# Head loops in half units, and an input stage that projects block 0 while the modulation lands

## The chip, the cores and the metric

The kernel runs on the 8 cores of one Trainium2 chip, each of which computes one of the 8 samples; the cores exchange nothing. The time is that of the slowest core in device microseconds. Engines are called PE (matmul), DVE (vector), ACT (activation), POOL and SP; SP only issues DMAs here.

## The reference, cut to what matters

```python
sh, sc, gt = split(silu(c) @ w_mod + b_mod, 3)          # same for c_ctx
hx = rms_norm(x, norm_g) * (1 + sc) + sh                # 2048 x 1024; hc: 256 x 1024 from ctx
q, k, v, z_a, u, v_g, z_b, g_a, g_b = split_columns(hx @ w_in)
s_f, s_b = context_states(hc @ w_k, hc @ w_v, lg_f, lg_b)      # 4 heads of 256
q, k = axial_rope(q / 16), axial_rope(k)
ret = retention_scan(q, k, v, lg_f, s_f, True) + reversed retention_scan(..., lg_b, s_b, False)
y_a = head_group_norm(ret) * silu(z_a)
y_b = gelu(u) * (ws @ layer_norm(gelu(v_g)) + bs) * silu(z_b)  # chunks of 128 tokens
merged = sigmoid(g_a) * (y_a @ w_proj_a) + sigmoid(g_b) * (y_b @ w_proj_b)
out = rms_norm(x + gt * (merged @ w_out), final_norm_g)
```

The retention scan goes over 16 chunks of 128 tokens: a state of 256 x 256 per head and direction is scaled and gets k^T v of each chunk.

## The kernel before, in words

Everything is written out by hand, engine by engine; each engine runs its list in order and waits on semaphores. hxT is hx transposed, 1024 features in 8 slices (kt) by 2048 tokens in 4 blocks (b) of 512, in bf16.

**Input stage** (`pe_start`, `act_start`, `dve_start`, `pool_start`, `sp_start`). SP loads x tiles of 128 tokens into four buffers, ACT squares and sums them (`act_stat`), DVE scales them to bf16 (`dve_xb`), PE transposes them (`pe_xtr`), DVE and ACT apply the modulation and write hxT (`dve_hx`, `act_hx`). The modulation comes from `pe_mod`: piece j of w_mod (wm, 12 pieces, loaded and cast to bf16 by POOL's queue into four buffers) gives the scale and shift of slice j, for j below 8; pieces 8 to 11 give the output gate. `act_decays` makes the decay tables out of rowA and cmat. Then head 0's k, q and v are projected: `pe_pair` makes one block of k or q (16 matmuls of 512 columns), `pe_v` half a block of v, `pe_ctx` those of the context tokens. DVE multiplies k and q with the rope tables (`dve_rope`, four products a unit), POOL adds them (`pool_rope`). A DMA transpose makes kn from k (`sp_ktr`).

**Head loops**, heads 0 to 3. `pe_back` goes over the chunks backward: `pe_kvb` makes k^T v of a chunk (2 matmuls), DVE updates the backward state S (`dve_sb`), ACT keeps a bf16 copy Tb. Between them stand the eight z groups. `pe_forward` goes forward in blocks of four chunks: `pe_scores`, then for each chunk `pe_kvf` (the forward state; `dve_sf`, bf16 copy Sf by `act_sf`), one unit of the next head's projection, and `pe_o`, the chunk's output from PT, qfb (q times decays, made by POOL in `pool_qfb`), Sf and Tb. `dve_bn` and `act_norm` normalise the output into ynb, `sp_ytr` transposes a block of it into yT by DMA, and `dve_ya` multiplies it into yaT, which holds silu(z). In head 3 the units are groups of u (`pe_u`).

**Gate and merge**, from 492 us: the rest of u, v_g with layer norm, z_b and the mixing, then the merge and the output projection.

The kernel's PSUM has eight banks ps0 to ps7. Banks 0 to 3 serve the projection units, 4 and 5 the outputs, 6 and 7 the states and scores; in the input stage 4 to 7 take the transposes.

## Time and profile before

| what | value |
|---|---|
| median of 3 runs (range) | 930.47 us (928.25 to 931.35) |
| the profiled execution | 927.51 us |
| its span on the slowest core, 0 | 926.4 us |
| spans of the 8 cores | 909.8 to 926.4 us |
| mean granted PE clock, core 0 | 0.976 |
| PE busy | 805.8 us, 87% |
| DVE, ACT, POOL busy | 449.2, 403.6, 326.7 us |

All rows are of core 0. "Busy" counts instructions, a wait counts as idle time of the engine. Granted clock 1.00 is 2.4 GHz. "releaser" names the instruction or transfer whose end freed the engine, as far as semaphores show it.

### The profile page before, as it was taken

How to read it: one execution, taken by the hardware profiler on the slowest of the kernel's cores; microseconds unless marked ns; L12 is line 12 of the kernel's file. 1: busy time of each engine (PE TensorE's matmuls, PEld its weight loads, DVE VectorE, ACT ScalarE, POOL GpSimd, SP SyncE). 2: the span in 40 equal slices, each digit the busy share in tenths (PEclk: the TensorE clock that was granted, in tenths of full speed). 3: DMA queues.
4: the chain of work that ended last, by engine and by line, in shares of the span. 5: the costliest groups of instructions: out<-in, count | busy, mean ns of one | idle time of the engine just before them, and what ended most of it. 6: DMA issues, size and time to landing. Idle time of an engine off the chain costs nothing.

```text
span 926.4 us, 14812 instructions; the slowest of 8 cores (909.8 to 926.4 us)
## 1 busy us (share of the span) xinstructions
PE 805.8 (87%) x4601; PEld 430.4 (46%) x4672; DVE 449.2 (48%) x755; ACT 403.6 (44%) x880; POOL 326.7 (35%) x409
## 2 busy tenths in 40 slices
PE   1156789989789888988889999999999999999997
PEld 1133465556356634564444544444444444444443
DVE  1223376676568656776562244688221121121477
ACT  3452447565655566566754366422211111111344
POOL 1213132475046514561682032566333332121100
PEclk9997799999899989999999999999999999999999
DMA  8999324111411141124504500400133420221386
GB/s 174 193 173 214 109 66 78 39 35 25 80 35 45 25 81 35 36 46 92 103 13 105 108 30 1 92 1 1 47 74 86 123 50 11 46 46 46 135 276 225
DMA packets 51164, 74.11 MB, mean 80 GB/s; under 512 B 36496, under 2 KB 36752, under 8 KB 49680
## 3 DMA queue, kind: packets, MB, share of 16 engines
q0 software_dynamic: 5904, 29.66, 18.1%
q1 hardware_dynamic: 45040, 43.24, 16.9%
q8 instruction: 40, 0.66, 0.3%
q14 instruction: 36, 0.29, 0.1%
q10 hardware_dynamic: 144, 0.26, 0.1%
HBM read 86.03 MB, written 8.39 MB: 102 GB/s over the span
## 4 chain that ended last, share of the span: by engine, by line
PE 69%; DMA 10%; DVE 6%; issue 6%; ACT 5%; POOL 3%; SPq 0%; DVEq 0%; ACTq 0%; POOLq 0%
PE ps L342 65%; DMA sb_rope<-rope 5%; DMA sb_yT<-sb_ynb 3%; DMA sb_xs<-x 2%; DVE sb_S L1095 1%; DVE sb_rtmp L1049 1%; ACT sb_junk L722 1%; PE ps L489 1%; POOL sb_qfb L1333 1%; POOL sb_qfb L1331 1%; PE ps L527 1%; DVE sb_S L1108 1%; PE ps L672 1%; DVE sb_xb L1002 1%; ACT sb_ynb L842 1%
## 5 line engine op out<-in xcount | busy, mean ns | idle before, releaser
L342 PE MATMUL ps<-sb_hxT,sb_wh 128*128 128x512 bf16 x744 | 182.0, 397 | 15.7 <-DVE sb_rtmp L1049 9.3
L342 PEld LDWEIGHTS ps<-sb_hxT,sb_wh 128*128 128x128 bf16 x768 | 77.2, 101 | 101.4 <-issue 28.5
L342 PE MATMUL ps<-sb_hxT,sb_w4s 128*128 128x512 bf16 x502 | 115.0, 379 | 0.6
L1269 DVE TENSOR_TENSOR sb_sga<-ps,sb_sga 128x512 f32<-128x512 f32 x32 | 22.1, 692 | 174.5 <-ACT sb_sgb L965 174.5
L964 ACT ACTIVATE sb_sga<-ps 128x512 f32<-128x512 f32 x32 | 19.1, 597 | 178.2 <-PE ps L342 178.2
L1446 POOL TENSOR_TENSOR sb_mT<-sb_sga,sb_sgb 128x512 bf16<-128x512 f32 x32 | 40.5, 1264 | 154.6 <-DVE sb_sgb L1270 154.6
L1317 POOL TENSOR_TENSOR sb_k<-sb_rtmp 128x512 bf16<-128x512 f32 x32 | 40.8, 1297 | 131.1 <-DVE sb_rtmp L1049 131.1
L342 PEld LDWEIGHTS ps<-sb_hxT,sb_w4s 128*128 128x128 bf16 x512 | 50.0, 98 | 60.4 <-issue 0.2
L1048 DVE TENSOR_TENSOR sb_rtmp<-ps,sb_rope 128x512 f32<-128x512 f32 x64 | 43.9, 686 | 59.5 <-PE ps L342 45.9
L342 PE MATMUL ps<-sb_wh,sb_hxT 128*128 128x256 bf16 x512 | 62.0, 277 | 0.0
L342 PE MATMUL ps<-sb_hxT,sb_wZ 128*128 128x512 bf16 x249 | 59.7, 379 | 1.7 <-ACT sb_szb L955 0.6
L342 PE MATMUL ps<-sb_yaT,sb_w4s 128*128 128x512 bf16 x250 | 60.0, 379 | 0.3
L342 PE MATMUL ps<-sb_hxT,sb_wU 128*128 128x512 bf16 x248 | 56.9, 379 | 0.4
L1095 DVE SCALAR_TENSOR_TENSOR sb_S<-sb_S,sb_gC,ps 128x512 f32<-128x512 f32 x60 | 44.8, 747 | 25.1 <-PE ps L489 15.2
L1108 DVE SCALAR_TENSOR_TENSOR sb_S<-sb_S,sb_gC,ps 128x512 f32<-128x512 f32 x60 | 44.6, 744 | 22.8 <-PE ps L527 17.5
L342 PE MATMUL ps<-sb_woutb,sb_mT 128*128 128x512 bf16 x251 | 55.2, 379 | 0.3
L342 PE MATMUL ps<-sb_wV,sb_hxT 128*128 128x512 bf16 x250 | 54.9, 379 | 0.3
L342 PEld LDWEIGHTS ps<-sb_wh,sb_hxT 128*128 128x128 bf16 x512 | 50.8, 99 | 6.7
L796 ACT ACTIVATE sb_Tb<-sb_S 128x512 bf16<-128x512 f32 x64 | 39.4, 628 | 26.0 <-DVE sb_S L1095 21.8
L1333 POOL TENSOR_TENSOR sb_qfb<-sb_q,sb_qdec 128x256 bf16<-128x256 bf16 x64 | 46.1, 720 | 0.0
L1331 POOL TENSOR_TENSOR sb_qfb<-sb_q,sb_qdec 128x256 bf16<-128x256 bf16 x64 | 43.5, 680 | 6.0 <-PE ps L342 6.0
L819 ACT ACTIVATE sb_Sf<-sb_S 128x512 bf16<-128x512 f32 x64 | 39.8, 621 | 9.0 <-DVE sb_S L1108 9.0
(150 smaller groups left out, 1322.9 us busy)
## 6 DMA issues: line engine op xcount, KB each, us to landing
sb_xs<-x SPq DMA_DIRECT2D x32, 512.0 KB, 6.3
sb_wh<-wh POOLq DMA_DIRECT2D x16, 512.0 KB, 8.5
sb_w4s<-w POOLq DMA_DIRECT2D x8, 1024.0 KB, 8.4
y<-sb_xs SPq DMA_DIRECT2D x15, 512.0 KB, 3.1
sb_wm<-wm POOLq DMA_DIRECT2D x12, 512.0 KB, 20.0
sb_wst<-wout SPq DMA_DIRECT2D x8, 512.0 KB, 6.2
sb_rope<-rope SPq DMA_DIRECT2D x4, 512.0 KB, 39.0
sb_wU<-wB POOLq DMA_DIRECT2D x1, 2048.0 KB, 13.7
```

The source lines that it names most:

```text
L342: last = pe.matmul(out, l, r, start=(i == 0), stop=(i == len(pairs) - 1))
L796: act.activation(out=Tb[:, c, :, :], in_=S32[:, 1, cur, :, :], func=AF.Copy).then_inc(tb_done.sem, 1)
L819: act.activation(out=Sf[c % 2][:], in_=S32[:, 0, c % 2, :, :], func=AF.Copy).then_inc(sf_done.sem, 1)
L964: act.activation(out=sga[n % 2][:], in_=ps[base][:], func=AF.Sigmoid)
L1048: dve.tensor_tensor(out=rt[:, 0, :], in0=ps[bank][:], in1=(cs, sn)[f], op=ALU.mult)
L1095: dve.scalar_tensor_tensor(out=S32[:, 1, 1 - cur, :, :], in0=S32[:, 1, cur, :, :], scalar=gC[:, 4 + h:5 + h], in1=ps[6 + (c + 1) % 2][:].r ...
L1108: dve.scalar_tensor_tensor(out=S32[:, 0, 1 - cur, :, :], in0=S32[:, 0, cur, :, :], scalar=gC[:, h:h + 1], in1=ps[6][:].rearrange("p (a b) ...
L1269: dve.tensor_tensor(out=sga[n % 2][:], in0=ps[base + 2][:], in1=sga[n % 2][:], op=ALU.mult)
L1317: pool.tensor_tensor(out=dst[:, f, :], in0=rt[:, 0, :], in1=rt[:, 1, :], op=(ALU.subtract, ALU.add)[f]).then_inc(rope_add.sem, 1)
L1331: pool.tensor_tensor(out=qfb[c % 3][:, 0, :, :], in0=q, in1=qdec[:, h, 0, :].unsqueeze(1).broadcast_to([128, 2, 128]), op=ALU.mult)
L1333: pool.tensor_tensor(out=qfb[c % 3][:, 1, :, :], in0=q, in1=qdec[:, h, 1, :].unsqueeze(1).broadcast_to([128, 2, 128]), op=ALU.mult).then_i ...
L1446: pool.tensor_tensor(out=mT[:, dtile, tb * 512:(tb + 1) * 512], in0=sga[n % 2][:], in1=sgb[n % 2][:], op=ALU.add).then_inc(m_done.sem, 1)
```

## The change

What it does:

- Input stage. x tiles 0 to 7 have eight buffers and are issued at once; wm has eight buffers. `pe_xtk` transposes slice kt of all eight tiles, `dve_hx0` or `act_hx0` (even or odd kt) modulates its 1024 tokens, and `pe_first` adds this slice to three pairs at once: k and q of block 0 and k of block 1, in banks 0 to 5. POOL's queue loads wh pieces 1 and 0 and wm piece 0 first, the next seven after x tile 5, wm 8 to 11 and wh piece 3 after rope work on block 2. The rope tables (4 x 512 KB) are no longer loaded: a table of 64 columns (ropec) is, and `act_rope` expands it. The decays are made head by head between hx0 slices. From block 2 on ACT modulates six slices, DVE two.
- Head loops. z, u and the next head's units are cut in halves (four matmuls of 512 columns or eight of 256); `pe_part` numbers those of a head 0 to 51. Backward steps have one half each, the last three already parts 0 to 2 of the next head; forward chunks have three.
- Orders of DVE, ACT and POOL go with that. dve_ya of block 3 goes from the backward steps to the end of the next head's first forward block, dve_ya of blocks 0 and 1 one block later, kb ahead of the state copies; one norm is moved ahead of the second ctx copy; qfb is made in another order.
- `dve_masks2` goes to the end of the input stage. The bias and gate rows (`pe_rows`) go from the start of the v_g loop into its step 10.

```diff
+    def pe_xtk(pe, kt):
+        if kt == 0:
+            pe.wait_ge(d_ident.sem, d_ident[0])
+        for t in range(8):
+            if kt == 0:
+                pe.wait_ge(xb_done.sem, xb_done[t])
+            last = pe.transpose(psb(6)[:, t * 128:(t + 1) * 128], xb[t][:, kt * 128:(kt + 1) * 128], ident[:])
+        last.then_inc(xtk_done.sem, 1)
...
+    def pe_first(pe, kt):
+        src = hxd_done if kt in hx_dve[0] else hxa_done
+        pe.wait_ge(src.sem, src[0, kt])
+        if kt < 7:
+            pe_xtk(pe, kt + 1)
+        for b, s in ((0, "k"), (0, "q"), (1, "k")):
+            w = 1 if s == "k" else 0
+            if kt == 0 and b == 0:
+                pe.wait_ge(d_wh[w].sem, d_wh[w][0])
+            for half in range(2):
+                last = pe.matmul(ps[pair_bank(0, b, s) + half][:], wh[:, w, kt, half * 128:(half + 1) * 128],
+                                 hxT[:, kt, b * 512:(b + 1) * 512], start=(kt == 0), stop=(kt == 7))
+            if kt == 7:
+                last.then_inc(qk_mm.sem, 1)
...
-        pe_z(pe, h, 0)
+        pe_z(pe, h, 0, 0)
+        pe_z(pe, h, 0, 1)
         pe_s0(pe, h, 1)
         pe_s0(pe, h, 0)
-        pe_z(pe, h, 1)
+        pe_z(pe, h, 1, 0)
+        pe_z(pe, h, 1, 1)
         for c in range(NT - 1, 0, -1):
             pe_kvb(pe, h, c)
-            if c % 2 == 0 and c >= 4:
-                pe_z(pe, h, 2 + (NT - 2 - c) // 2)
+            if c >= 4:
+                pe_z(pe, h, 2 + (NT - 1 - c) // 2, (NT - 1 - c) % 2)
+            elif h < H - 1:
+                pe_part(pe, h + 1, 3 - c)
+            else:
+                pe_u(pe, 3 - c)
...
+        pe_mod(pe, 0)
+        pe_xtk(pe, 0)
+        for kt in range(8):
+            if kt < 7:
+                pe_mod(pe, kt + 1)
+            pe_first(pe, kt)
+        pe_pair0(pe, 1, "q")
+        pe_v0(pe, 0)
+        pe_v0(pe, 1)
...
-        pe_kvf(pe, h, c)
-        pe_pair(pe, n, b, "k")
-        pe_o(pe, h, c)
-        pe_kvf(pe, h, c + 1)
-        pe_pair(pe, n, b, "q")
-        pe_o(pe, h, c + 1)
-        pe_kvf(pe, h, c + 2)
-        pe_v(pe, n, b, 0)
-        pe_o(pe, h, c + 2)
-        pe_kvf(pe, h, c + 3)
-        pe_v(pe, n, b, 1)
-        if b == 3:
-            pe_ctx(pe, n, 0)
-        pe_o(pe, h, c + 3)
-        if b == 3:
-            pe_ctx(pe, n, 1)
+        for c in range(4 * b, 4 * b + 4):
+            pe_kvf(pe, h, c)
+            for p in range(3):
+                pe_part(pe, h + 1, 3 + 3 * c + p)
+            if c == NT - 1:
+                pe_part(pe, h + 1, 51)
+            pe_o(pe, h, c)
...
+    def act_rope(act, b):
+        if b == 0:
+            act.wait_ge(d_rope.sem, d_rope[0])
+        out = rope[:, :, b * 512:(b + 1) * 512].rearrange("p a (r c) -> p a r c", c=64)
+        act.activation(out=out[0:64], in_=ropec[0:64, :, 8 * b:8 * b + 8].unsqueeze(3).broadcast_to([64, 2, 8, 64]),
+                       func=AF.Copy)
+        act.activation(out=out[64:128], in_=ropec[64:128, :, :].unsqueeze(2).broadcast_to([64, 2, 8, 64]),
+                       func=AF.Copy).then_inc(rope_set.sem, 1)
...
-        act_hx(act, 0)
-        act_hx(act, 1)
-        act_decays(act)
+        act_hx0(act, 1)
+        act_lg(act)
+        for b in blocks:
+            act_rope(act, b)
+            if b > 0:
+                act_hx0(act, 2 * b + 1)
+            act_decays(act, b)
+        for t in range(8, 12):
+            act_stat(act, t)
...
+        dve_ab(dve, 0)
+        dve_hx0(dve, 0)
+        dve_ab(dve, 1)
+        dve_ab(dve, 2)
+        dve_hx0(dve, 2)
         dve_masks(dve)
-        for s in "kq":
-            for b in range(2):
-                dve_rope(dve, 0, b, s)
-        for t in range(8, 12):
-            dve_xb(dve, t)
+        dve_ab(dve, 3)
+        dve_ab(dve, 4)
+        dve_hx0(dve, 4)
+        dve_ab(dve, 5)
+        dve_ab(dve, 6)
+        dve_hx0(dve, 6)
+        dve_ab(dve, 7)
+        dve_rope(dve, 0, 0, "k")
+        dve_rope(dve, 0, 0, "q")
+        dve_xb(dve, 8)
+        dve_xb(dve, 9)
+        dve_rope(dve, 0, 1, "k")
+        dve_xb(dve, 10)
+        dve_rope(dve, 0, 1, "q")
+        dve_xb(dve, 11)
...
+        dve_kb(dve, h, 3)
+        dve_kb(dve, h, 2)
+        if h > 0:
             dve_ya(dve, h - 1, 2)
         dve_s0(dve, h, 1)
         dve_s0(dve, h, 0)
-        dve_kb(dve, h, 3)
-        dve_kb(dve, h, 2)
         for c in range(NT - 1, 0, -1):
             dve_sb(dve, h, c)
             if c in (11, 7):
                 dve_kb(dve, h, (c - 7) // 4)
-            if c == 12 and h > 0:
-                dve_ya(dve, h - 1, 3)
...
+        if b > 0:
+            dve_bn(dve, h, c - 1)
         dve_pt(dve, h, b)
         dve_sf(dve, h, c)
-        if b > 0:
-            dve_bn(dve, h, c - 1)
         dve_rope(dve, n, b, "k")
         dve_sf(dve, h, c + 1)
         dve_bn(dve, h, c)
-        dve_rope(dve, n, b, "q")
+        dve_rope_half(dve, n, b, "q", 0)
+        dve_sf(dve, h, c + 2)
+        dve_rope_half(dve, n, b, "q", 1)
         dve_bn(dve, h, c + 1)
-        dve_sf(dve, h, c + 2)
+        dve_bn(dve, h, c + 2)
         dve_sf(dve, h, c + 3)
-        dve_bn(dve, h, c + 2)
-        if 0 < b < 3:
-            dve_ya(dve, h, b - 1)
+        if b == 0 and h > 0:
+            dve_ya(dve, h - 1, 3)
+        elif b >= 2:
+            dve_ya(dve, h, b - 2)
...
+        pool_wh(pool, 0, 1)
+        pool_wh(pool, 0, 0)
+        pool_wm(pool, 0)
         pool.memset(ss[:], 0.0).then_inc(ss_set.sem, 1)
         pool.memset(mhalf[:], -0.5).then_inc(mhalf_set.sem, 1)
-        for j in range(4, 8):
+        pool.wait_ge(d_xs[5].sem, d_xs[5][5])
+        for j in range(1, 8):
             pool_wm(pool, j)
-        for s in (1, 0, 2):
-            pool_wh(pool, 0, s)
-        for j in range(8, 10):
-            pool_wm(pool, j)
-        pool_wh(pool, 0, 3)
-        for j in range(10, 12):
-            pool_wm(pool, j)
-        for s in "kq":
-            for b in range(2):
-                pool_rope(pool, 0, b, s)
-        for b in (2, 3):
+        pool_wh(pool, 0, 2)
+        for b in range(2):
             for s in "kq":
                 pool_rope(pool, 0, b, s)
+        pool_rope(pool, 0, 2, "k")
+        pool_rope(pool, 0, 2, "q")
+        pool_wh(pool, 0, 3)
+        for j in range(8, 12):
+            pool_wm(pool, j)
+        pool_rope(pool, 0, 3, "k")
+        pool_rope(pool, 0, 3, "q")
...
+        for c in range(3):
...
-        if b > 0:
-            pool_qfb(pool, h, c + 1)
         pool_rope(pool, n, b, "k")
-        pool_qfb(pool, h, c + 2)
         pool_qfb(pool, h, c + 3)
+        if b < 3:
+            pool_qfb(pool, h, c + 4)
         pool_rope(pool, n, b, "q")
         if b < 3:
-            pool_qfb(pool, h, c + 4)
+            pool_qfb(pool, h, c + 5)
+            pool_qfb(pool, h, c + 6)
...
+        sp.dma_start(out=ropec[:], in_=ropec_d).then_inc(d_rope.sem, 16)
         for t in range(8):
             sp_x(sp, t)
+        sp.dma_start(out=cmat[:], in_=cmat_d).then_inc(d_dec.sem, 16)
         sp.dma_start(out=rowA[:], in_=rowA_d.partition_broadcast(128)).then_inc(d_dec.sem, 16)
-        sp.dma_start(out=cmat[:], in_=cmat_d).then_inc(d_dec.sem, 16)
-        sp_rope(sp, 0)
-        sp_rope(sp, 1)
-        sp.wait_ge(mod_mm.sem, mod_mm[7])
+        sp.wait_ge(mod_mm.sem, mod_mm[5])
         for t in range(8, 12):
             sp_x(sp, t)
-        sp_rope(sp, 2)
-        sp_rope(sp, 3)
         sp_ktr(sp, 0, 0)
+        for t in range(12, 16):
+            sp_x(sp, t)
         sp_ktr(sp, 0, 1)
-        for t in range(12, 18):
+        for t in range(16, 18):
```

PE at the program's start, before: a tile is transposed whole, then a modulation product (sb_wm), each for itself.

```order
L378 MATMUL ps<-sb_ident,sb_xb 128x128 [waits barrier_Pool_Activation_PE_DVE_SP_release,d_ident,xb_done]
L378 MATMUL ps<-sb_ident,sb_xb 128x128 x7
L342 MATMUL ps<-sb_sc,sb_wm 128x2 [waits sc_done,d_wm0]
L342 MATMUL ps<-sb_sc,sb_wm 128x2 x15
L378 MATMUL ps<-sb_ident,sb_xb 128x128 [waits xb_done]
L378 MATMUL ps<-sb_ident,sb_xb 128x128 x7
L342 MATMUL ps<-sb_sc,sb_wm 128x2 [waits d_wm1]
L342 MATMUL ps<-sb_sc,sb_wm 128x2 x15
L378 MATMUL ps<-sb_ident,sb_xb 128x128 [waits xb_done]
L378 MATMUL ps<-sb_ident,sb_xb 128x128 x7
L342 MATMUL ps<-sb_sc,sb_wm 128x2 [waits d_wm2,ab_done]
L342 MATMUL ps<-sb_sc,sb_wm 128x2 x15
```


PE there after the change (`pe_xtk` is L384, `pe_first` L435):

```order
L351 MATMUL ps<-sb_sc,sb_wm 128x2 [waits barrier_Pool_Activation_PE_DVE_SP_release,sc_done,d_wm0]
L384 MATMUL ps<-sb_ident,sb_xb 128x128 [waits d_ident,xb_done]
L384 MATMUL ps<-sb_ident,sb_xb 128x128 [waits xb_done] x7
L351 MATMUL ps<-sb_sc,sb_wm 128x2 [waits d_wm1,ab_done]
L384 MATMUL ps<-sb_ident,sb_xb 128x128 [waits hxd_done]
L384 MATMUL ps<-sb_ident,sb_xb 128x128 x7
L435 MATMUL ps<-sb_hxT,sb_wh 128x512 [waits d_wh1]
L435 MATMUL ps<-sb_hxT,sb_wh 128x512
L435 MATMUL ps<-sb_hxT,sb_wh 128x512 [waits d_wh0]
L435 MATMUL ps<-sb_hxT,sb_wh 128x512 x3
L351 MATMUL ps<-sb_sc,sb_wm 128x2 [waits d_wm2,ab_done]
```


The matmuls on hxT and wh have moved in between the modulation products.

DVE at the turn from head 0 to head 1, before, from the yaT product of block 2 on:

```order
L1140 SCALAR_TENSOR_TENSOR sb_yaT<-sb_yT,sb_colv,sb_yaT 128x512 [waits z_out,d_yT0]
L1140 SCALAR_TENSOR_TENSOR sb_yaT<-sb_yT,sb_colv,sb_yaT 128x512
L1074 COPY sb_S<-ps 128x512 [waits cst_mm,tb_done]
L1074 COPY sb_S<-ps 128x512 [waits cst_mm,sf_done]
L1084 TENSOR_SCALAR sb_kS<-sb_kn,sb_kdec 128x1024 [waits d_kn3,kvf_mm]
L1084 TENSOR_SCALAR sb_kS<-sb_kn,sb_kdec 128x1024 [waits d_kn2,kvf_mm]
L1095 SCALAR_TENSOR_TENSOR sb_S<-sb_S,sb_gC,ps 128x512 [waits kvb_mm,s0_done]
L1095 SCALAR_TENSOR_TENSOR sb_S<-sb_S,sb_gC,ps 128x512 [waits kvb_mm,sb_done,tb_done] x3
L1140 SCALAR_TENSOR_TENSOR sb_yaT<-sb_yT,sb_colv,sb_yaT 128x512 [waits z_out,d_yT1]
L1140 SCALAR_TENSOR_TENSOR sb_yaT<-sb_yT,sb_colv,sb_yaT 128x512
L1095 SCALAR_TENSOR_TENSOR sb_S<-sb_S,sb_gC,ps 128x512 [waits kvb_mm,sb_done,tb_done]
```


DVE there after the change, from the last normalisation on:

```order
L1247 BN_STATS sb_gst<-ps 128x6 [waits o_mm]
L1253 BN_AGGR sb_gmv<-sb_gst 128x2 [waits bns_done,gnm_done]
L1206 TENSOR_SCALAR sb_kS<-sb_kn,sb_kdec 128x1024 [waits d_kn3,kvf_mm]
L1206 TENSOR_SCALAR sb_kS<-sb_kn,sb_kdec 128x1024 [waits d_kn2,kvf_mm]
L1262 SCALAR_TENSOR_TENSOR sb_yaT<-sb_yT,sb_colv,sb_yaT 128x512 [waits z_out,d_yT0]
L1262 SCALAR_TENSOR_TENSOR sb_yaT<-sb_yT,sb_colv,sb_yaT 128x512
L1196 COPY sb_S<-ps 128x512 [waits cst_mm,tb_done]
L1196 COPY sb_S<-ps 128x512 [waits cst_mm,sf_done]
L1217 SCALAR_TENSOR_TENSOR sb_S<-sb_S,sb_gC,ps 128x512 [waits kvb_mm,s0_done]
L1217 SCALAR_TENSOR_TENSOR sb_S<-sb_S,sb_gC,ps 128x512 [waits kvb_mm,sb_done,tb_done] x4
L1206 TENSOR_SCALAR sb_kS<-sb_kn,sb_kdec 128x1024 [waits d_kn1,kvb_mm]
L1217 SCALAR_TENSOR_TENSOR sb_S<-sb_S,sb_gC,ps 128x512 [waits kvb_mm,sb_done,tb_done] x4
```


The kS scalings have moved ahead of the state copies (COPY), and the second yaT product is gone from the state updates.

PE in head 0's backward steps, before, from z group 1 on (rows that repeat are left out):

```order
L489 MATMUL ps6<-sb_v3,sb_kS1 128x256 [waits kb_out,v_out,s0_done]
L489 MATMUL ps7<-sb_v3,sb_kS1 128x256 [waits s0_done]
L342 MATMUL ps2<-sb_hxT,sb_wh 128x512 [waits ctx_out]
L342 MATMUL ps2<-sb_hxT,sb_wh 128x512 x7
L489 MATMUL ps6<-sb_v3,sb_kS1 128x256 [waits sb_done]
L489 MATMUL ps7<-sb_v3,sb_kS1 128x256 [waits sb_done]
L342 MATMUL ps3<-sb_hxT,sb_wh 128x512 [waits ctx_out]
```


PE there after the change, from the first kvb:

```order
L572 MATMUL ps6<-sb_v3,sb_kS1 128x256 [waits kb_out,v_out,s0_done]
L555 MATMUL ps0<-sb_hxT,sb_wh 128x512 [waits ctx_out]
L555 MATMUL ps0<-sb_hxT,sb_wh 128x512 x3
L572 MATMUL ps7<-sb_v3,sb_kS1 128x256 [waits s0_done]
L555 MATMUL ps0<-sb_hxT,sb_wh 128x512 x4
L572 MATMUL ps6<-sb_v3,sb_kS1 128x256 [waits sb_done]
L555 MATMUL ps1<-sb_hxT,sb_wh 128x512 [waits ctx_out]
L555 MATMUL ps1<-sb_hxT,sb_wh 128x512 x3
L572 MATMUL ps7<-sb_v3,sb_kS1 128x256 [waits sb_done]
L555 MATMUL ps1<-sb_hxT,sb_wh 128x512 x4
```


A z group of eight matmuls has become two of four, one behind each kvb.

## Rows read from the trace of the kernel before

**Rows 1.** The page's part 1: busy us (share), instructions of each engine

```profile
PE 805.8 (87%) x4601; PEld 430.4 (46%) x4672; DVE 449.2 (48%) x755; ACT 403.6 (44%) x880; POOL 326.7 (35%) x409
```

**Rows 2.** Stretches: each engine's busy us, granted clock, DMA share, GB/s

```profile
0.00:141.00 141.00, 74.80 (x621) 48.38 (x627) 49.99 (x102) 59.50 (x152) 32.11 (x42) 0.90 0.76 153
141.00:492.00 351.00, 306.26 (x1944) 183.53 (x1968) 229.57 (x414) 213.55 (x496) 168.04 (x232) 0.98 0.27 51
```

**Rows 3.** Waits of PE before 141 us: us in total, times, longest

```profile
PE ps L378 <- DVE sb_xb L1002: 27.2, 12, 12.2
PE ps L342 <- DMA sb_wm<-wm: 22.4, 8, 5.9
```

**Rows 4.** DMA from 143 to 163 us in 40 slices of 0.5 us

```profile
GB/s 213 188 172 221 205 221 197 229 205 197 213 229 213 188 8 0 0 0 0 33 0 0 0 0 0 0 0 0 0 0 0 0 0 0 0 90 66 180 221 213
```

**Rows 5.** Timeline: modulation product of piece 7 on PE, Squares of tiles 0, 7

```profile
49.53 0.57 PE L342 MATMUL ps<-sb_sc,sb_wm 128*128 128x2 bf16 x16 [5.95 <-DMA sb_wm<-wm]
...
8.15 1.06 ACT L722 ACTIVATE sb_junk<-sb_xs 128x1024 bf16<-128x1024 f32 x1 [3.74 <-DMA sb_xs<-x]
...
43.08 1.06 ACT L722 ACTIVATE sb_junk<-sb_xs 128x1024 bf16<-128x1024 f32 x1 [2.83 <-DMA sb_xs<-x]
```

**Rows 6.** Timeline: rope products on DVE, the second with no wait

```profile
75.20 0.69 DVE L1048 TENSOR_TENSOR sb_rtmp<-ps,sb_rope 128x512 f32<-128x512 f32 x1 [8.23 <-DMA sb_rope<-rope]
75.81 0.68 DVE L1049 TENSOR_TENSOR sb_rtmp<-ps,sb_rope 128x512 f32<-128x512 f32 x1
```

**Rows 7.** Timeline of PE, 55 to 145 us

```profile
55.58 6.85 PE L342 MATMUL ps<-sb_hxT,sb_wh 128*128 128x512 bf16 x31
67.23 6.11 PE L342 MATMUL ps<-sb_hxT,sb_wh 128*128 128x512 bf16 x16 [4.79 <-DVE sb_rtmp L1049]
...
105.40 8.54 PE L342 MATMUL ps<-sb_hxT,sb_wh 128*128 128x512 bf16 x31 [3.73 <-ACT sb_hxT L742]
...
140.90 1.67 PE L342 MATMUL ps<-sb_hxT,sb_wh 128*128 128x512 bf16 x7
```

**Rows 8.** Waits of PE, 141 to 492 us: us in total, times, longest

```profile
PE ps L489 <- DVE sb_S L1095: 15.5, 14, 3.8
...
PE ps L342 <- POOL sb_qfb L1333: 5.1, 10, 1.2
```

**Rows 9.** Timeline of the first turn: PE, DVE, SP's queue

```profile
230.70 1.89 PE L342 MATMUL ps<-sb_hxT,sb_wh 128*128 128x512 bf16 x8
...
245.73 3.62 PE L342 MATMUL ps<-sb_hxT,sb_wh 128*128 128x512 bf16 x8
...
237.50 0.75 DVE L1095 SCALAR_TENSOR_TENSOR sb_S<-sb_S,sb_gC,ps 128x512 f32<-128x512 f32 x1 [0.17 <-DVE sb_S L1095]
242.08 1.41 DVE L1140 SCALAR_TENSOR_TENSOR sb_yaT<-sb_yT,sb_colv,sb_yaT 128x512 bf16<-128x512 bf16 x2 [3.83 <-DMA sb_yT<-sb_ynb]
...
232.65 1.29 SPq L1483 DMA_TRANSPOSE sb_yT<-sb_ynb  x1
```

**Rows 10.** Stretches at the first and third turn, columns as in rows 2

```profile
229.00:258.00 29.00, 21.78 (x110) 10.33 (x111) 16.95 (x25) 19.20 (x39) 4.83 (x8) 0.88 0.42 75
419.00:446.00 27.00, 22.07 (x114) 10.56 (x114) 17.60 (x26) 19.64 (x40) 3.42 (x5) 0.94 0.44 80
```

**Rows 11.** Timeline of ACT and SP's queue in the input stage

```profile
55.63 2.79 ACT L742 ACTIVATE sb_hxT<-ps,sb_bcol,sb_acol 128x512 bf16<-128x512 bf16 x4 [4.21 <-PE ps L378]
...
59.30 0.39 ACT L756 ACTIVATE sb_tmpE<-sb_cmat,sb_lg 128x128 f32<-128x128 f32 x1
...
61.58 0.39 ACT L756 ACTIVATE sb_tmpE<-sb_cmat,sb_lg 128x128 f32<-128x128 f32 x1
...
26.39 0.51 SPq L1491 DMA_DIRECT2D sb_rowA<-rowA  x1
...
DMA to landing us min/median/max: 23.1/23.1/23.1
```

**Rows 12.** Timeline of PE: a kvf in head 0 forward

```profile
190.77 0.38 PE L527 MATMUL ps<-sb_v,sb_kS 128*128 128x256 bf16 x2 [1.25 <-DVE sb_S L1108]
```

489 lines of the change are left out of this document (273 added, 216 removed).

## The prediction, made before the changed kernel ran

> **What bounds the kernel now.** I read the page first. TensorE (PE) is busy 805.8 of 926.4 us, the next engine 449.2 [rows 1]; so the time is PE's work, plus its idle 120.6 us, plus what the work loses at a low clock. The question for any edit is which of PE's idle time it can remove. The stage windows say where that is: 141 - 74.8 = 66 us before 141 us, 351 - 306.3 = 45 us in the head loops (141 to 492) [rows 2], so only some 10 us in all the rest, the program's end included. I expect nothing from that part.
>
> The table of waits for the first 141 us says what PE waited for: xb, which is x scaled (27.2 us), and the modulation pieces wm (22.4), then rope products and hxT [rows 3]. Behind these stands the DMA system: a string of weight pieces of 512 KB, alone for 7 us, came at some 205 GB/s (172 to 229) [rows 4], so 2.5 us each, and x and wm together take about 5 us a pair: x tiles 0 to 7 are squared from 8.15 to 43.08 us, and the modulation product of piece 7, which slice 7 needs, stands at 49.53 us [rows 5]. Then the rope tables: DVE waits 8.23 us for the second block of them, until 75.20 us [rows 6]. At 105.40 us PE begins the k pair of block 2, at 140.90 us head 0's first z group [rows 7].
>
> For the head loops the table has nine rows that sum to 42.8 us: 15.5 for the backward state, 5.1 for qfb (POOL), the others for the forward state, ynb, Sf and kS [rows 8]. The longest, 3.8 us, has a clear story [rows 9]: the transpose of yT is issued at 232.65 us, DVE stands 3.83 us at the yaT product until 242.08 us, and the backward state is queued behind it. PE then runs slowly: eight matmuls of 512 columns take 3.62 us at 245.73 us where the same eight took 1.89. The granted clock over the 29 us of this turn is 0.88; it is so in the next one too, and less low in the third [rows 10].
>
> **The change part by part.** *Input stage, DMA.* The rope tables (4 x 512 KB) go; a small table comes, which ACT expands. That alone is 10 us of transfer at 2.5 us per 512 KB. Two wh pieces and wm piece 0 now go ahead; pieces 1 to 7 wait for x tile 5; pieces 8 to 11 go behind rope work. Up to the last wm needed: 8 x + 2 wh + 8 wm = 18 pieces, 45 us, plus 3 us of start and some 2 us for cmat, rowA and the small table: 50 us, against 49.53 us now for the last mod product [rows 5]. So the modulation itself lands no sooner. What is new is that head 0's k, q of block 0 and k of block 1 are accumulated slice by slice while it lands.
>
> *Input stage, ACT.* I think ACT, not DMA, ends last here. The decays wait for rowA and cmat. Now rowA lands at 26.39 + 23.1 = 49.5 us, 6.4 us behind x tile 7 [rows 5, 11]. After the change some 12.5 pieces go through up to x tile 7, hence 3 + 31 = 34 us, and rowA at about 40 us. The order of ACT from there: two small rows 0.6; four rope parts, two instructions of 1024 columns each, at 1.06 like the Square, 8.5 us; decays for heads 0 to 2 at 2.28 each (59.30 to 61.58), 6.8; hx0 for slices 3, 5, 7 at twice 0.70, at most 1.4 each, 4.2 [rows 11]. Sum 20 us; the last hx0 ends near 60 us and the last six matmuls take 1.3 us (0.22 each) or 2.3 (0.38 each) [rows 7]: first three pairs ready at F = 62 us. Bounds of F: 54 if rowA comes with the first pieces, when the DMA sum above rules (50 us + transposes 1.0, hx0 1.4, matmuls 1.3), 70 if cmat and rowA fall behind the wm pieces by as much as the 23 to 26 us they need now.
>
> *From F to block 2.* DVE: k and q of block 0, 2.4 us each (four products, 0.6 apart [rows 6]), two xb at 0.75, k of block 1, xb, q of block 1: 12 us; then the last xb. PE does the q pair (3.5 at 0.22 a matmul) and v of blocks 0 and 1 (as many columns each) in the shadow of this, then transposes four x tiles, which wait for block 1's q: done at F + 15. Now ACT makes six of the eight hx slices, not four: 6 x 0.70 = 4.2 us. Block 2's k pair starts at F + 19.5 = 81.5 us, against 105.40. Of DVE's old wait on rope nothing is left. From there the order is nearly the old one (35.5 us from 105.40 to 140.90), so the heads begin near 117 us: **24 us less**. wh piece 3 and wm 8 to 11 leave after block 2's q is added, some 12.5 us behind block 2's start, and need 5 x 2.5 + 2 us, thus 27 us: under cover of the 32 us that PE needs to reach their products. Without this cover each late microsecond is one of PE.
>
> *Head loops.* The units (pairs, v, ctx, z, u) are cut in two halves of about 0.87 us. Going backward, every chunk step has one half beside it, also steps 3 to 1, where now nothing covers DVE. PE's beat is 0.22 + 0.87 = 1.09 us, DVE's state step 0.17 + 0.75 = 0.92 [rows 9]: it just fits. Going forward, a chunk is kvf, three halves and o: 0.22 + 2.6 + 0.55 = 3.4 us each, evenly, where now the v steps are 2.5 us and the pair steps 4.2; the waits for S (1.25), ynb and Sf sit in the short ones [rows 12]. Laid out by DVE's new order (PT, state, k rope 2.4, state, bn, half q rope, state, half q rope, two bn, state, yaT 1.4) DVE needs 0.7 + 4 x 0.75 + 8 x 0.6 + 4 x 0.8 + 1.4 = 13 us of a 14 us block (four chunks and the scores), and each state is there 1.5 us or more ahead of its kvf. POOL has four adds and four qfb in a block as it has now. In head 3 a chunk grows from 2.5 us of work (one u group) to 3.4, so POOL's 5.1 us of waits go; the added u work is taken from the gate stage, so it costs nothing.
>
> *The yaT product of block 3* moves from the backward steps to the end of the next head's first forward block, some 30 us behind its transpose, which lands in 9.4 us (232.65 to 242.08). The block 2 product remains ahead of the state copies; its transpose is issued a block earlier, and I expect it to have landed. kb goes ahead of it, which wants the kn transposes in time. Next late at the turn: ctx 1 on ACT now comes behind a norm (five small instructions). I leave 1 us per turn and some for the forward blocks: 5 us in all. So 42.8 - 5, about **37 us less**. The clock: 29 x 0.12 = 3.5 us of it are missing in such a turn, of which PE had work for part: the slow row above is 1.7 us longer than its like. Three turns, about **5 us less.**
>
> masks2 and the bias rows are only moved: masks2 (nine small DVE instructions, up to 3 us) stands ahead of kb and the state copies of head 0, with two z groups of PE beside it (2 x 1.73) as cover; the rows cost PE the same at either place.
>
> **Sum.** 24 + 37 + 5 = 66. The profiled execution took 927.5 us (span 926.4), the median shown is 930.5. So 861.5 for a like execution, 864.5 by the median; I say **864 us**.
>
> A rule that speaks against the input stage: a burst of matmuls behind a wait ran at 0.38 us each (67.23 us, behind 4.79 us idle) against 0.22 [rows 7], which are the two levels, 1.2 and 2.4 GHz, mixed and pure. The Trainium skill, "TensorE: Matmul & The Clock Gate", section "HAM oscillation — how this bites in real kernels", describes kernels in which each burst behind a DMA wait begins cold, and advises to keep the bursts together. The new stage makes eight such bursts. By the rule all 48 matmuls would be slow, 48 x 0.16 = 8 us, but seven bursts are under the wait for the next slice; by the row only the last six and the next pair count, 1 to 3.5 us, of which the DVE chain above hides the pair. The estimate has the slow value for the last burst in it.
>
> **Rivals.** (a) *The input stage brings little*: ACT's string or late rowA puts F at 70 or more, or the bursts at 0.38 us a matmul (2.3 us and 1 us of transposes in each slice) end last, or wh and wm pieces come late at the end. For: everything above hangs on one in-order ACT queue. Against: 20 us of work only. Then 10 us instead of 24: 878. (b) *The waits come back in the even beat*: another queue (qfb on POOL, norm on ACT, half rope on DVE) ends last, 0.4 us a chunk over 64 chunks is 26 us. For: the backward beat has 0.17 us of slack. Then 864 + 26 = 890. (c) *Both go better*: F at 54 and no residue: 930.5 - 32 - 43 - 6 = 850. (d) *Slower than before*: the new DVE order makes kvf wait for the state in each forward chunk, since a half q rope and two bn stand ahead of it; the nearest wait is 1.25 us. With all else as forecast it needs 66/64, over 1 us on every chunk, to decide; at 1.25 us a chunk it gives 80 us back: 944. Against: the layout above has 1.5 us in hand.
>
> **How the numbers follow.** Forecast 0.58 (its own range 855 to 874), (a) 0.17, (b) 0.12, (c) 0.09, (d) 0.04. The range 851 to 888 takes in (a) and the nearer part of (b) and (c), and the bounds of F (8 us either way). What a measurement can tell here is about 0.3%, 3 us. Faster 0.95, same 0.01, slower 0.04: only (d) is not faster.
>
> **What would show it.** In the new profile: the first three pairs complete at 58 to 66 us with ACT's rope, decay and hx rows unbroken in front of them; no wait on a rope transfer; the first z group at 112 to 123 us; no wait of DVE's yaT rows at the turns; granted clock 1.00 there; PE's waits in the head loops under 10 us in all; PE idle near 60 us. Wrong would be: long waits of hx0 on the modulation (DMA ends last), z's or mod's waits on wh or wm around 115 us, or kvf rows that wait for S each chunk.

## The result, and the profile after

The changed kernel takes 848.64 us (median of 8 runs, 847.67 to 850.25), the kernel before, run beside it, 928.73 (8 runs, 926.42 to 933.09): a ratio of 0.9135, interval 0.9117 to 0.9154. The prediction was 864, with a range from 851: the sign and many steps held, but the gain was 80 us where 66 were summed, and the time lies 2.4 us under the range. Here and below, runs in which cores of one die ran at a lower clock than the others are left out of the times, but the ratios and intervals still hold a few of them (ya3_only's takes in two, of 921.17 and 922.66 us).

The changed kernel was not run again beside the experiments. The kernel before was: its medians there are 926.4, 928.4 and 927.8 us, against 928.7 here. So a difference of 2 us between an experiment and 848.64 us says little by itself.

The page of the profiled execution (848.74 us, span 847.6, core 3), part 1, answers to [rows 1]:

```profile
PE 788.1 (93%) x4672; PEld 429.5 (51%) x4672; DVE 441.3 (52%) x747; ACT 413.1 (49%) x888; POOL 326.7 (39%) x409
```

PE's idle time is 847.6 - 788.1 = 59.5 us, against 120.6; and the busy time is 17.7 us less for the same matmuls. The forecast had 61 us of the first and 5 us of the second, and the miss comes from the second. The stretches by stage, columns as in [rows 2]; the first z group stands at 119.43 us, the last u group of the head loops ends at 440.6:

```profile
0.00:119.40 119.40, 67.83 (x623) 43.42 (x624) 45.70 (x84) 68.89 (x160) 33.93 (x42) 0.95 0.81 165
119.40:440.60 321.20, 320.59 (x2104) 199.96 (x2102) 228.11 (x426) 223.65 (x513) 167.66 (x235) 0.99 0.33 57
```

In the head loops PE is busy 320.6 of 321.2 us. In the kernel before the like stretch runs from 140.90 to 519.48 us, 378.6 us long. So the change of 78.8 us in the profiled execution is 21.5 in the input stage (140.90 to 119.43), 57.5 in the loops (378.6 to 321.1), and -0.1 in the rest (406.9 to 407.0). By the table below some 46 of the 57.5 lie in the first three heads and 13.6 in head 3 with its u groups (99.0 us from the last product of vc and kcb to the last u group on core 0 before, 85.4 on core 3 after); the stretch ahead of head 0's first such product became 1.9 us longer. Waits of PE over the whole span after (us in total, times, longest), which answer to [rows 3, 8]:

```profile
PE ps L351 <- DMA sb_wm<-wm: 29.7, 5, 22.8
PE ps L384 <- DVE sb_xb L1118: 9.6, 6, 2.1
PE ps L351 <- ACT sb_hxT L835: 5.2, 2, 4.4
...
PE ps L435 <- ACT sb_hxT L820: 1.4, 1, 1.4
PE ps L572 <- DVE sb_S L1217: 0.6, 3, 0.2
```

Of 42.8 us of waits in the head loops [rows 8] 0.6 are left; the others listed belong to the input stage and the gate stage. The timeline of PE in the input stage answers to [rows 7]: a modulation piece, bursts of six matmuls, the q pair of block 1, the k pair of block 2, the last modulation product and head 0's first z group:

```profile
37.37 0.57 PE L351 MATMUL ps<-sb_sc,sb_wm 128*128 128x2 bf16 x16 [2.59 <-DMA sb_wm<-wm]
...
38.61 2.77 PE L435 MATMUL ps<-sb_hxT,sb_wh 128*128 128x512 bf16 x6
...
42.15 1.46 PE L435 MATMUL ps<-sb_hxT,sb_wh 128*128 128x512 bf16 x6
...
50.15 2.40 PE L435 MATMUL ps<-sb_hxT,sb_wh 128*128 128x512 bf16 x6
...
60.42 1.46 PE L435 MATMUL ps<-sb_hxT,sb_wh 128*128 128x512 bf16 x6 [1.44 <-ACT sb_hxT L820]
61.71 3.62 PE L351 MATMUL ps<-sb_hxT,sb_wh 128*128 128x512 bf16 x16
...
80.33 9.94 PE L351 MATMUL ps<-sb_hxT,sb_wh 128*128 128x512 bf16 x32 [4.36 <-ACT sb_hxT L835]
...
119.00 0.57 PE L351 MATMUL ps<-sb_sc,sb_wm 128*128 128x2 bf16 x16 [2.85 <-DMA sb_wm<-wm]
119.43 3.57 PE L555 MATMUL ps<-sb_hxT,sb_wh 128*128 128x512 bf16 x8
```

And ACT: what its string began behind, and the end of the string in front of the last burst (decays, rope block 3 in two instructions, hx0 of slice 7), unbroken since 43.47 us:

```profile
38.97 1.20 ACT L820 ACTIVATE sb_hxT<-ps,sb_bcol,sb_acol 128x1024 bf16<-128x1024 bf16 x1 [5.46 <-PE ps L384]
...
56.94 1.04 ACT L946 ACTIVATE sb_rope<-sb_ropec 64x1024 f32<-64x1024 f32 x1
57.99 1.05 ACT L948 ACTIVATE sb_rope<-sb_ropec 64x1024 f32<-64x1024 f32 x1
59.07 1.20 ACT L820 ACTIVATE sb_hxT<-ps,sb_bcol,sb_acol 128x1024 bf16<-128x1024 bf16 x1
```

One table serves all the kernels below, in us. It is read from the first and the last of the 16 products of vc and kcb (four at the start of each head), on the eight cores of each profiled execution: when the first stands, how long from there to the last, head 3's ("three heads"), and how long from that to the end. Three heads hold two of the three turns from one head to the next; the third lies in the last column.

| kernel | head 0 at | three heads | rest |
|---|---|---|---|
| before | 133.0 to 142.4 | 271.2 to 278.2 | 503.5 to 506.2 |
| after | 116.6 to 122.8 | 232.0 to 233.2 | 492.3 to 492.5 |
| input_only | 113.8 to 122.9 | 277.1 to 281.8 | 503.6 to 508.9 |
| loops_only (cores 0 to 5) | 134.5 to 139.5 | 232.0 to 232.1 | 492.3 to 492.4 |
| ya3_only | 134.8 to 139.9 | 264.5 to 264.8 | 501.8 to 503.7 |
| ya3_back | 115.6 to 122.0 | 241.5 to 247.0 | 493.9 to 499.4 |
| whole_units | 115.2 to 122.2 | 276.4 to 281.6 | 492.0 to 492.2 |
| forward_whole | 113.9 to 121.7 | 267.5 to 272.4 | 492.0 to 492.1 |
| old_orders | 115.2 to 121.0 | 247.3 to 251.5 | 492.2 to 492.4 |
| dve_extra | 114.0 to 120.1 | 244.6 to 245.1 | 496.4 to 496.5 |
| wm_early | 115.0 to 116.5 | 232.8 to 232.9 | 492.3 to 492.6 |
| act_order | 113.8 to 122.1 | 232.1 to 232.9 | 492.3 to 492.4 |
| hx_split | 111.0 to 119.7 | 232.0 to 233.2 | 492.3 to 492.5 |
| all_three | 110.8 to 114.2 | 232.9 to 233.0 | 492.3 to 492.6 |

The time of a run is that of its slowest core, so a spread between the cores counts. Where PE always has work, or has only short waits at full clock (ya3_only, dve_extra), the three heads take the same on all cores within 1.2 us; with longer waits they differ by 4 to 7 us.

### The profile page after: what moved, and what is told of

Read it like the earlier page. It is cut to its first block, busy times and chain, and to the rows that moved or that the text cites. A ratio compares the mean times of both kernels' runs of the same rounds, so it can differ in the third digit from the quotient of the medians.

```text
span 847.6 us, 14911 instructions; the slowest of 8 cores (841.8 to 847.6 us)
## 1 busy us (share of the span) xinstructions
PE 788.1 (93%) x4672; PEld 429.5 (51%) x4672; DVE 441.3 (52%) x747; ACT 413.1 (49%) x888; POOL 326.7 (39%) x409
## 4 chain that ended last, share of the span: by engine, by line
PE 84%; DMA 6%; ACT 4%; issue 2%; DVE 2%; POOL 1%; SPq 1%; DVEq 0%; ACTq 0%; POOLq 0%
PE ps L351 58%; PE ps L512 10%; PE ps L652 7%; PE ps L555 5%; DMA sb_wm<-wm 3%; DMA sb_xs<-x 3%; PE ps L617 2%; PE ps L572 1%; PE ps L759 1%; DVE sb_rtmp L1168 1%; DVE sb_rtmp L1167 1%; POOL sb_q L1459 1%; ACT sb_hxT L835 0%; ACT sb_hxT L820 0%; ACT sb_Tb L891 0%
## 5 line engine op out<-in xcount | busy, mean ns | idle before, releaser
L512 PE MATMUL ps<-sb_hxT,sb_wh 128*128 128x512 bf16 x384 | 89.7, 379 | 0.0
L1473 POOL TENSOR_TENSOR sb_qfb<-sb_q,sb_qdec 128x256 bf16<-128x256 bf16 x64 | 42.9, 671 | 86.1 <-DVE sb_kS L1206 64.9
L555 PE MATMUL ps<-sb_hxT,sb_wh 128*128 128x512 bf16 x256 | 66.1, 387 | 0.0
L351 PE MATMUL ps<-sb_wh,sb_hxT 128*128 128x256 bf16 x512 | 60.3, 273 | 0.0
L1230 DVE SCALAR_TENSOR_TENSOR sb_S<-sb_S,sb_gC,ps 128x512 f32<-128x512 f32 x60 | 44.6, 744 | 26.7 <-PE ps L617 25.9
L512 PEld LDWEIGHTS ps<-sb_hxT,sb_wh 128*128 128x128 bf16 x384 | 37.6, 98 | 36.4
L1217 DVE SCALAR_TENSOR_TENSOR sb_S<-sb_S,sb_gC,ps 128x512 f32<-128x512 f32 x60 | 44.8, 747 | 20.3 <-PE ps L572 13.1
```

Source lines behind the costliest of these rows:

```text
L351: last = pe.matmul(out, l, r, start=(i == 0), stop=(i == len(pairs) - 1))
L512: last = pe.matmul(ps[bank][:], wh[:, w, kt, half * 128:(half + 1) * 128], hxT[:, kt, b * 512:(b + 1) * 512], start=(kt == 0), stop=(kt == 7))
L555: last = pe.matmul(ps[z_bank(h, zn)][:], wh[:, 3, kt, dt * 128:(dt + 1) * 128], hxT[:, kt, tb * 512:(tb + 1) * 512], start=(kt == 0), stop ...
L1217: dve.scalar_tensor_tensor(out=S32[:, 1, 1 - cur, :, :], in0=S32[:, 1, cur, :, :], scalar=gC[:, 4 + h:5 + h], in1=ps[6 + (c + 1) % 2][:].r ...
L1230: dve.scalar_tensor_tensor(out=S32[:, 0, 1 - cur, :, :], in0=S32[:, 0, cur, :, :], scalar=gC[:, h:h + 1], in1=ps[6][:].rearrange("p (a b) ...
L1473: pool.tensor_tensor(out=qfb[c % 3][:, 0, :, :], in0=q, in1=qdec[:, h, 0, :].unsqueeze(1).broadcast_to([128, 2, 128]), op=ALU.mult)
```

## Experiments: the two halves of the change

Theory 1: the input stage and the loops gain each for itself, and the loops give more than forecast, since a wait costs more than its row says. Rival: the two need each other, or one number of the forecast was met by chance.

**input_only** has the new input stage, with the functions of heads 0 to 3 as before; only whole units are asked of it (the diff is against the changed kernel, and cut):

```diff
+    def pe_pair(pe, n, b, s):
+        for p in range(4):
+            pe_part(pe, n, 12 * b + (0 if s == "k" else 4) + p)
...
-            for p in range(3):
-                pe_part(pe, h + 1, 3 + 3 * c + p)
+        pe_pair(pe, n, b, "k")
```

> The changed input stage, with the head loops and the gate stage of before (whole units, the old orders). Theory 1, the parts add up and the input stage's part was sized about right: head 0's first z group comes near 119 us as in the changed kernel against 140.9 before, so 928.7 - 20 = 909 us. Theory 2, the miss of 15 us against the forecast lies in the input stage (something later that it leaves better, such as the clock or the DMA queues in head 0): 895 us or less. Rival: the old loops give the 20 us back: 920 us or more.

Measured: 908.99 and 911.34 us, the kernel before beside it 924.63 to 927.02; ratio 0.9828, interval 0.9801 to 0.9854. That is 16 us less. The table says where the rest of the 19 us went that head 0 comes earlier: the old loops take 277 to 282 us behind the new input stage, 271 to 278 behind the old. Why they take longer there was not tried.

**loops_only** is the reverse: the old input stage, the new functions from the first head on (diff against the kernel before, cut).

```diff
-        pe_z(pe, h, 0)
+        pe_z(pe, h, 0, 0)
+        pe_z(pe, h, 0, 1)
...
+            else:
+                pe_part(pe, h + 1, 3 - c)
```

> The input stage of before, with the head loops, unit halves, orders and gate stage of the change. Theory 1: all that the forecast undersized is here, 58 us of gain instead of 42: 871 us. Theory 2 (the loops are worth the forecast 42 us and the rest came with the input stage): 887 us. PE's waits between 141 us and the end of head 3 under 2 us in either.

Measured: 865.01 us in one run, against 924.63 to 927.02: 61 us less, where the forecast's loops gave 42 and theory 1 had 58. In its other runs the cores with a mean clock of 0.98 or more took 858.9 to 865.0 us. Nothing in the loops depends on the new input stage: the three heads take 232.0 us, as in the changed kernel. 16 + 61 = 77, nearly the whole 80. How the 58 us divide between the first three heads and head 3 is only read from the table; no run changes head 3 alone.

## Experiments: what a wait costs

**ya3_only** is the kernel before with one instruction pair moved: the yaT product of block 3. (Its third place, in head 3, is left out of the diff.)

```diff
-            if c == 12 and h > 0:
-                dve_ya(dve, h - 1, 3)
...
+        if b == 0 and h > 0:
+            dve_ya(dve, h - 1, 3)
```

> The kernel before with one edit: the yaT product of block 3 moves from the backward steps to the end of the next head's first forward block. Its waits on the transpose are 3.8 + 3.1 + 1.5 = 8.4 us in the trace before. Theory A, a stall costs what the waits list: 928.7 - 8.4 = 920 us. Theory B, a stall costs its wait, the matmuls that then run at the low clock and the drain of the last matmul that the list counts as busy: 914 to 916 us, and the granted clock at the turns is 1.00. Rival: the stall goes to the next thing that is late: 925 us or more.

Measured: 909.03 and 909.53 us against 924.63 to 927.02, 17 us less, more than theory B gave; the ratio with the two runs named above is 0.9886, interval 0.9803 to 0.9969, and 0.98 without them. In three heads, two of whose turns count here, it is 13.4 us on core 0 (278.1 to 264.7), while the listed waits fall by 8.0 (34.3 to 26.3 in this stretch). The rest is in the busy time: the stretches of three heads, columns as in [rows 2], of before, of this kernel and of the changed one:

```profile
142.40:420.50 278.10, 242.44 (x1582) 150.04 (x1599) 187.96 (x334) 166.19 (x414) 130.86 (x157) 0.98 0.26 49
```
```profile
136.60:401.30 264.70, 238.03 (x1601) 148.92 (x1600) 189.26 (x334) 165.89 (x414) 131.72 (x157) 1.00 0.27 51
```
```profile
122.80:355.20 232.40, 231.99 (x1600) 152.24 (x1599) 181.75 (x334) 166.94 (x418) 127.10 (x154) 1.00 0.30 54
```

Here the price of a wait comes apart. Idle goes 35.7, 26.7, 0.4 us. Busy goes 242.4, 238.0, 232.0 for the same matmuls: the first 4.4 us go with the low clock behind the turns (granted clock 0.98 to 1.00), the other 6.0 stand at full clock. There the second kernel has 34 waits in 26.3 us, the third next to none; 6.0 / 34 = 0.18 us each. This is a division over kernels that differ in more than these waits; the next rows show the 0.16 of it directly.

One of them by itself, from the kernel before ([rows 12], with what stands ahead of it):

```profile
188.92 0.38 PE L342 MATMUL ps<-sb_Sf,sb_qfb 128*128 128x256 bf16 x2
189.14 0.38 PE L342 MATMUL ps<-sb_Tb,sb_qfb 128*128 128x256 bf16 x2
```

Two such matmuls have the next ones behind them after 0.22 us (188.92 to 189.14); the next starts at 190.77. So 190.77 - 189.36 = 1.41 us are lost, the row says 1.25, and 0.16 hides in the 0.38 of "busy". The Trainium skill, "Perfetto Trace Analysis", section "Tensor Engine Instruction (MATMUL, LD_WEIGHTS)", says that the profiler computes a matmul's end from the instruction's size rather than observing it. The trace agrees: ends overlap the next start by 0.16 us wherever PE is not waiting.

**ya3_back** puts the same pair back into the changed kernel, at its old place.

```diff
+            if c == 12 and h > 0:
+                dve_ya(dve, h - 1, 3)
...
-        if b == 0 and h > 0:
-            dve_ya(dve, h - 1, 3)
-        elif b >= 2:
+        if b >= 2:
```

> The changed kernel with one edit undone: the yaT product of block 3 stands again behind the backward state step of chunk 12. The transpose is issued about as long ahead of it as before, so DVE waits some 3 us in each of three turns. Theory A, listed waits alone: 848.6 + 8 = 857 us. Theory B, with low clock and drains: 861 to 863 us, with a granted clock near 0.9 at the turns. Rival: the even beat absorbs it: 851 us or less.

Measured: 866.2 us (865.24 to 866.79), 17.6 more; ratio to before 0.9352, interval 0.9335 to 0.9368. So neither theory held: A took the listed wait for the price, B 1.5 to 1.8 times 8 us, and the waits were longer than the 8 us that both started from. The timeline of PE on core 3 at the first turn shows what it is:

```profile
206.27 0.38 PE L572 MATMUL ps<-sb_v,sb_kS 128*128 128x256 bf16 x2
206.48 1.03 PE L555 MATMUL ps<-sb_hxT,sb_wh 128*128 128x512 bf16 x4
212.18 0.59 PE L572 MATMUL ps<-sb_v,sb_kS 128*128 128x256 bf16 x2 [4.67 <-DVE sb_S L1217]
212.56 1.91 PE L555 MATMUL ps<-sb_hxT,sb_wh 128*128 128x512 bf16 x4
214.26 0.63 PE L572 MATMUL ps<-sb_v,sb_kS 128*128 128x256 bf16 x2
214.69 1.91 PE L555 MATMUL ps<-sb_hxT,sb_wh 128*128 128x512 bf16 x4
216.40 0.64 PE L572 MATMUL ps<-sb_v,sb_kS 128*128 128x256 bf16 x2
216.82 1.08 PE L555 MATMUL ps<-sb_hxT,sb_wh 128*128 128x512 bf16 x4
217.74 0.38 PE L572 MATMUL ps<-sb_v,sb_kS 128*128 128x256 bf16 x2
```

Four steps from 206.27 to 217.74 take 11.47 us; at 1.085 each they are 4.34. So the turn costs 7.1 us, of which the wait's row has 4.67; 0.17 is the hidden end, and 2.3 are the steps behind it, two of them at 1.2 GHz (1.91 us for four matmuls of 512 columns, against 1.03). The three heads hold two such turns: their waits sum to 9.6 us on this core (4.67, 4.50 and two of 0.20), and the heads are 14.6 longer (247.0 to 232.4), half as much again. The third turn waits 3.39 us, in the last column of the table, which is 5.2 longer on this core (497.6 to 492.4).

## Experiments: what keeps PE fed, the cut or the orders

The change cuts PE's units in halves and rewrites the orders on DVE, ACT and POOL. Theory 1: the even cut does it. Rival: the orders do.

**whole_units** keeps all of the change and gives heads 0 to 2 whole units on PE again (the place of the ctx units is left out of the diff).

```diff
-            if c >= 4:
-                pe_z(pe, h, 2 + (NT - 1 - c) // 2, (NT - 1 - c) % 2)
-            elif h < H - 1:
-                pe_part(pe, h + 1, 3 - c)
+            if h < H - 1:
+                if c % 2 == 0 and c >= 4:
+                    pe_z(pe, h, 2 + (NT - 2 - c) // 2, 0)
+                    pe_z(pe, h, 2 + (NT - 2 - c) // 2, 1)
...
-            for p in range(3):
-                pe_part(pe, h + 1, 3 + 3 * c + p)
+            for p in ((0, 1, 2, 3), (4, 5, 6, 7), (8, 9), (10, 11))[i]:
+                pe_part(pe, h + 1, 12 * b + p)
```

> The changed kernel, whose PE order in heads 0 to 2 goes back to whole units: a whole z group beside every second backward step and none beside steps 3 to 1, whole pair groups of four halves in the first two chunks of a forward block, v groups of two halves in the last two, ctx at the very end. The orders on DVE, ACT and POOL, the place of the yaT product and the input stage stay those of the change. Theory 1 (it is the even cut in halves that keeps PE fed): the kernel before with only the yaT product of block 3 moved still had 26.7 us of idle time and 6.0 us of longer busy time in three heads, and most of this returns: 849 + 20 to 33, 869 to 882 us. Rival (the redone orders of DVE, ACT and POOL do it, the cut only follows): under 5 us return, 849 to 854 us.

**forward_whole** has only the second of these two edits.

> The changed kernel with halves beside every backward step kept, and only the forward blocks of heads 0 to 2 with whole units. It divides the loss of the run above between the two directions. Theory 1: the rows of the kernel before put about 5 us of waits for the backward state outside the turns, against some 20 us for S, ynb, Sf and qfb in the forward blocks, so most of the loss is here: 865 to 876 us, 4 to 8 less than the run above. Rival (the uncovered backward steps cost most, since the low clock follows them): 850 to 857 us.

Measured: 895.3 us (892.85 to 896.95), 47 more than the changed kernel, and 883.2 us (882.96 to 883.92), 34 to 35 more; ratios to before 0.9621 (0.9543 to 0.97) and 0.9495 (0.9404 to 0.9587). Both are past the top of what theory 1 gave, so something was left out of it. Waits of PE in the head loops, of whole_units and of forward_whole:

```profile
PE ps L351 <- ACT sb_ynb L943: 28.5, 12, 2.9
PE ps L572 <- DVE sb_S L1223: 3.5, 6, 0.9
PE ps L351 <- ACT sb_Sf L920: 3.0, 3, 1.0
```
```profile
PE ps L351 <- ACT sb_ynb L941: 28.6, 12, 2.9
```

One wait, once in every forward block of three heads, 2.4 us each: in whole_units on core 2, for instance, ACT's v of the second half begins at 174.53 us, two norms are queued behind it, and PE's o of the last chunk waits 2.79 us, until 177.22, for the first of them:

```profile
174.53 0.60 ACT L873 ACTIVATE sb_v<-ps 128x512 bf16<-128x512 f32 x1 [1.34 <-PE ps L351]
...
177.22 0.37 PE L351 MATMUL ps<-sb_v,sb_PT 128*128 128x256 bf16 x1 [2.79 <-ACT sb_ynb L943]
```

In the new order norm c+1 stands behind the second v, which with halves is done a chunk earlier. The new orders on whole units are worse than the old ones (276 to 282 us for three heads, against 264.7 in ya3_only). So this pair does not tell cut from orders; it tells that they belong together.

**old_orders** is the corner that was missing: halves on PE, and the functions of DVE, ACT and POOL in heads 0 to 2 as before (yaT of block 3 stays moved); of the edit, the rope and state steps of DVE's forward block:

```diff
-        dve_rope_half(dve, n, b, "q", 0)
+        dve_rope(dve, n, b, "q")
+        dve_bn(dve, h, c + 1)
         dve_sf(dve, h, c + 2)
-        dve_rope_half(dve, n, b, "q", 1)
-        dve_bn(dve, h, c + 1)
-        dve_bn(dve, h, c + 2)
+        dve_sf(dve, h, c + 3)
         dve_bn(dve, h, c + 2)
-        dve_sf(dve, h, c + 3)
```

> The changed kernel with halves on PE, whose orders on DVE, ACT and POOL in heads 0 to 2 are those of the kernel before (the yaT product of block 3 stays where the change puts it). It is the fourth corner beside the changed kernel (halves, new orders: three heads in 232.0 us), the kernel before with yaT moved (whole units, old orders: 264.7) and the whole units under the new orders (276 to 282). Theory 1 (cut and orders only work together: the old orders put each norm and state step where the whole units left room): the waits in the forward blocks stay, three heads in 255 to 270 us, 872 to 887 us in all. Rival (the even cut alone feeds PE, whatever the order): under 240 us, below 858 us in all.

Measured: 862.7 us (862.16 to 863.63), 14 more than the changed kernel; ratio to before 0.9294, interval 0.9249 to 0.934. It falls between the two, outside both ranges. The four corners, in us for three heads, all with the yaT product moved (the first corner is ya3_only, the only one behind the old input stage, and input_only above showed the old loops 4 to 6 us longer behind the new one; so the comparisons with it are that uncertain):

| | old orders | new orders |
|---|---|---|
| whole units | 264.5 to 264.8 | 276.4 to 281.6 |
| halves | 247.3 to 251.5 | 232.0 to 233.2 |

The cut alone brings 13 to 17 us, about half of the 32; the orders alone cost 12 to 17, and with the cut they bring 14 to 19. What is left with the old orders is again a list of single waits, here on core 1:

```profile
PE ps L512 <- ACT sb_v L867: 6.4, 11, 0.7
PE ps L572 <- DVE sb_kS L1206: 4.8, 2, 2.4
```

The second is kb behind the yaT product and the state copies at the turn, which the change puts ahead of them.

**dve_extra** asks how near the even beat is to DVE's limit, on which rival (b) of the forecast lived. It adds one DVE instruction to each backward step.

```diff
+        dve.scalar_tensor_tensor(out=scr[:], in0=S32[:, 1, cur, 0, :], scalar=gC[:, 4 + h:5 + h],
+                                 in1=ps[6 + (c + 1) % 2][:, 0:256], op0=ALU.mult, op1=ALU.add)
         dve.scalar_tensor_tensor(out=S32[:, 1, 1 - cur, :, :], in0=S32[:, 1, cur, :, :],
```

> The changed kernel with one more DVE instruction of 256 columns ahead of the state update in each of the 15 backward steps of every head (it writes to a scratch tile; no result changes). The forecast's rival (b) lived on this: the backward beat is 1.09 us on PE against 0.92 on DVE. Theory 1 (the beat is what counts, nothing is stored up): some 0.42 us more makes DVE's beat 1.34, 0.25 over PE's, 60 steps: 15 us, at full clock 864 us, with a low clock behind it up to 870. Rival (PE runs ahead of DVE, and the steps' slack and the z groups around them swallow it): 849 to 853 us.

Measured: 863.5 us (862.15 to 863.77), 14.8 more, as theory 1 had it; ratio to before 0.9278, interval 0.9188 to 0.9368. PE and DVE on core 2:

```profile
127.92 0.38 PE L573 MATMUL ps<-sb_v,sb_kS 128*128 128x256 bf16 x2
127.94 0.48 DVE L1218 SCALAR_TENSOR_TENSOR sb_scr<-sb_S,sb_gC,ps 128x256 f32<-128x256 f32 x1 [0.17 <-DVE sb_S L1220]
128.34 0.74 DVE L1220 SCALAR_TENSOR_TENSOR sb_S<-sb_S,sb_gC,ps 128x512 f32<-128x512 f32 x1
...
129.23 0.38 PE L573 MATMUL ps<-sb_v,sb_kS 128*128 128x256 bf16 x2
```

DVE's step is now 0.17 + 0.40 + 0.74 = 1.31 us, and PE's beat is the same (127.92 to 129.23), where it was 1.08. 60 steps at 0.23 are 14 us. Of the 12.2 us that three heads take longer here (244.6, against 232.4 on core 3 of the changed kernel) the table of waits has 4.5 us, in 11 waits: most stalls of 0.23 us lie under the modelled end with no wait beside them. The granted clock over this stretch is 1.00.

## Experiments: the input stage, and a better kernel

Three edits, each at one wait of the changed kernel's input stage.

**wm_early**: wh piece 3 and the modulation pieces 8 to 11 ahead of POOL's rope of block 2.

```diff
+        pool_wh(pool, 0, 3)
+        for j in range(8, 12):
+            pool_wm(pool, j)
         pool_rope(pool, 0, 2, "k")
         pool_rope(pool, 0, 2, "q")
```

> The changed kernel with wh piece 3 and wm pieces 8 to 11 issued ahead of POOL's rope work of block 2 instead of behind it, some 12 to 20 us earlier. Theory 1: the 2.85 us wait at mod product 11 goes, and the low clock of the z group behind it (3.57 us where the like took 1.89) with it: 849 - 4.5, 844 to 846 us. Rival (these 2.5 MB then stand in the way of x tiles 12 to 15 and the kn transposes, and the wait turns up at block 3): 848 us or more.

Measured: 843.8 us (842.75 to 843.81), 4.8 less, as theory 1 had it. Its ratio to before, 0.9066, has an interval of 0.8979 to 0.9154 that reaches the changed kernel's 0.9135; what carries the reading is that the wait is gone from the trace. The z group behind the last modulation product is at full clock, and all eight cores start head 0 within 1.5 us of each other (115.0 to 116.5), where they were 6.2 apart. The three heads, at 232.8 on every core, give 0.4 to 0.8 back on some.

**act_order**: hx0 of slices 3, 5, 7 no longer stand behind decays and rope blocks 2 and 3.

```diff
-        for b in blocks:
-            act_rope(act, b)
-            if b > 0:
-                act_hx0(act, 2 * b + 1)
-            act_decays(act, b)
+        act_rope(act, 0)
+        act_hx0(act, 3)
+        act_rope(act, 1)
+        act_hx0(act, 5)
+        act_hx0(act, 7)
+        act_decays(act, 0)
+        act_rope(act, 2)
```

> The changed kernel with ACT's order in the input stage redone: hx0 of slices 3, 5 and 7 wait only for the small rows and rope blocks 0 and 1; the decays and rope blocks 2 and 3 go into ACT's idle times behind. Same instructions. Theory 1 (ACT's string sets the first pairs' end, as the forecast said): the string in front of the last hx0 loses 3 decays and one rope block and half of its waits, and what is left is transposes, hx0 and mod pieces in turn: the q pair of block 1 starts at 56 to 57.5 us instead of 61.7, the time is 849 - 4 to 5, 844 to 845 us. Rival (the landing of the modulation pieces is right behind: PE already waited 0.53 and 0.88 us for pieces 3 and 4): 1 to 2 us only, 847 us.

Measured: 846.5 us (846.48 to 847.91), 2.1 less, the rival's figure and not theory 1's. By times alone this is not clear of the noise (the changed kernel's runs begin at 847.67, the ratio's interval is 0.9078 to 0.9167). The timeline of PE on core 2, last two modulation pieces and the last burst:

```profile
51.93 0.54 PE L351 MATMUL ps<-sb_sc,sb_wm 128*128 128x2 bf16 x16 [1.20 <-DMA sb_wm<-wm]
...
54.87 0.54 PE L351 MATMUL ps<-sb_sc,sb_wm 128*128 128x2 bf16 x16 [0.64 <-DMA sb_wm<-wm]
...
57.38 1.46 PE L435 MATMUL ps<-sb_hxT,sb_wh 128*128 128x512 bf16 x6 [0.21 <-ACT sb_hxT L820]
58.67 3.62 PE L351 MATMUL ps<-sb_hxT,sb_wh 128*128 128x512 bf16 x16
```

The q pair of block 1 starts 3.0 us earlier (58.67 here, 61.71 on core 3 of the changed kernel), and now DMA is what ends last. So ACT did set the end of the first pairs in the changed kernel, and the landing was 3 us behind it. Most of the 3.0 us are lost before block 2: the transposes of its tiles wait 2.21 us for a rope product (1.71 in the changed kernel) and then take 3.15 us instead of 1.72, so its k pair starts at 79.22 us, 1.1 earlier. On three of the eight cores (1, 5 and 7) the transposes kept their 1.72 us. The wait for the last modulation piece grows from 2.85 to 3.22 us and takes 0.4 more.

**hx_split**: the hx slices of blocks 2 and 3 four to DVE, four to ACT.

```diff
-    hx_dve = {0: (0, 2, 4, 6), 2: (0, 1), 3: (0, 1), 4: (0, 1, 4, 5)}
+    hx_dve = {0: (0, 2, 4, 6), 2: (0, 1, 2, 3), 3: (0, 1, 2, 3), 4: (0, 1, 4, 5)}
```

> The changed kernel with the hx slices of blocks 2 and 3 divided four to DVE and four to ACT instead of two to six. Theory 1: the wait of block 2's k pair (4.36 us, until ACT's sixth slice) is shorter by two ACT slices of 0.69 us, the wait of block 3's goes, and the slow clock behind the first is milder: 849 - 2 to 3, 846 to 847 us. Rival (DVE's two more slices hold up the rope of block 2 and with it POOL and the next transposes): 849 us, no change.

Measured: 845.4 us (845.35 to 846.75), 3.2 less; ratio to before 0.9114, interval 0.9047 to 0.9181. The wait in front of block 2's k pair goes from 4.36 to 3.03 us, its 32 matmuls from 9.94 to 8.75, and the 0.87 us wait at block 3 to 0.21: 3.2 us. The stretches agree with the time here, and the slowest core's head 0 is 3.1 us earlier in the table.

**all_three** has the three edits.

> The changed kernel with the three edits together: wh 3 and wm 8 to 11 early, ACT's input order redone, hx slices divided four and four. Theory 1 (they cut different waits of one chain): 843.8 with the first alone, less 4 to 5 and 2 to 3: 836 to 838 us. Rival (the landing of the pieces ends last once ACT is out of the way): 841 to 843 us.

Measured: 840.7 us (840.2 to 841.57, 5 runs), ratio to before 0.9057, interval 0.9019 to 0.9096, below the changed kernel's 0.9117 to 0.9154. It is the fastest kernel here, 8 us under the changed one, which is the rival's figure. The edits alone sum to 10. The trace has PE waiting for most of the modulation pieces (1.20 us for piece 7 on core 7), and again 2.19 us for a rope product ahead of block 2's transposes, which then take 3.15 us; how the missing 2 us divide over these was not tried.

## Why the prediction was right, and where it failed

*Bounds.* Held: PE's work sets the time and everything was in its idle time and clock. The rest of the program moved by 0.1 us. PE's idle time came out at 59.5 us, as forecast (near 60), but two errors met there: the input stage lost 14.6 us of idle time (66.2 to 51.6; its other 6.9 us are busy time), not 24, and the head loops 44.2, not 37. Of the 15.4 us between 864 and 848.6, 1.8 are the kernel before itself, 930.5 us then and 928.7 now; without them the time would lie 0.6 us under the range.

*Input stage, DMA and ACT.* F was put at 62 us, measured 61.71, and here luck helped. The length of ACT's string held: 20.2 us from 40.07 to 60.27 us, where 20 were summed. Its start did not come from where the forecast had it. rowA was expected near 40 us as what releases the string; it landed at 33.1 us (8.27 + 24.8). The string began at 40.07 because ACT had first to make hx0 of slice 1, for which it waited 5.46 us on PE's transposes, and PE on a modulation piece until 37.37 us. act_order shows that ACT, once started, set F, and that DMA stood 3 us behind; the lower bound of F was 54, and with ACT out of the way the first pairs end at 58.7 us (act_order). Block 2's k pair was put at 81.5, measured 80.33. The bursts: six of the eight took 1.46 us for six matmuls, full clock; slow were the one behind a wait of 2.59 us (2.77) and the one after 1.49 us of waiting (2.40). The estimate had the slow value (2.3 us) for the last burst; it took 1.46. Together these two bursts lost 2.2 us. The rule cited in the forecast from the Trainium skill ("TensorE: Matmul & The Clock Gate", section "HAM oscillation — how this bites in real kernels") is that in the kernels it describes each burst behind a DMA wait begins cold. Of three bursts here with a DMA wait ahead, two did (2.59 us of wait; 0.88 us and 1.49 us more for ACT) and one did not (0.53 us).

*The cover of wh 3 and wm 8 to 11.* Failed, by 4.5 us. POOL began to issue them at 97.03 us, 16.7 behind block 2's start and not 12.5, and PE's wait for the last of them ended at 119.0, 22 us later, where 14.5 were counted. The core's DMA moved 80 to 175 GB/s in that time (stretches of 4 to 6 us), not 205; kn transposes were on it too, but which of them held the pieces up wasn't tried. PE was there at 116.15, waited 2.85 us, and the z group behind it ran slow (3.57 us for 1.89). This is why head 0 began at 119.4 and not at 117; wm_early took 4.8 us back. From block 2's k pair to the first z group it took 39.1 us, where 35.5 were carried over from the kernel before.

*Head loops.* This is the step that failed and put the time out of the range. The direction was right, the sizes were not: "42.8 - 5" and "about 5 us" for the clock, 42 us together, measured 57.5. Its terms:

- The residue of 5 us was 0.6: the waits fell by 42.2. The layout of DVE's order in the forecast had its 1.5 us in hand, and no new wait came at the turns.
- The price of a wait was taken from its row. The nine rows [rows 8] count 55 waits (14, 6, 10, 7, 5, 4, 3, 4 and 2); at 0.16 us each, which the modelled end hides, they are some 8.8 us more, an estimate from the one wait measured above. ya3_only shows the same size (6.0 us in 34 waits), dve_extra the extreme of it.
- The clock: what remains of 57.5 after 42.2 and 8.8 is 6.5 us, against 5. This one is a remainder, and it holds 2.0 us of idle time that stood in no listed row (44.8 us idle, 42.8 listed); 4.4 us of it show, as busy time between before and ya3_only in three heads.

*The yaT product.* Right in mechanism, wrong in size: the three stalls were 8.4 us of rows (3.8, 3.1 and 1.5) and moving it took 17 us off the kernel before; in the changed kernel they were 12.6 us on the slowest core (4.67, 4.50 and 3.39) and cost 17.6.

*masks2 and the bias rows at nothing.* Held: masks2 runs at 119.85 to 122.3 us beside the first z group, and the state copies behind it wait only for PE; the bias rows and v_g together take 58.8 us at either place (519.32 to 578.14 before, 440.55 to 499.37 after).

*Rivals.* (a) did not come, but for the late pieces at the end: F was on time. (b) did not come, but was near: dve_extra shows that 0.40 us more of DVE in each backward step costs 15 us, so there is little behind the 0.17 us of slack. (c) named 850 us, by F at 54 and 43 + 6 us in the loops; the time came near it with F at 62 and 57.5 in the loops, which is luck in the number. (d) had no trace: no kvf row waits. The range ended at 851 because the only case below it was one with a better F; the error of the loops' own sum had no bound of its own in it.

What stays open: how the 6.5 us of the clock divide over the single waits; what in head 3 gave its 13.6 us, of which listed waits were 8.3; and which of the moved orders (ynb's norm, qfb, kb) counts for how much, as old_orders undoes them all at once.

## To carry to other kernels

A wait of PE costs its row, plus some 0.16 us that the modelled end of the matmul ahead hides, plus the slow stretch behind it: in ya3_back 9.6 us of listed waits cost 14.6 over two turns. So count the waits as well as summing them; read what a loop could gain from its steps' distance in time (1.31 against 1.085 us), not from the table of waits. An order and a cut that were written for each other are changed together: alone the cut brought about half and the orders a loss.

## What the runs showed of the hardware beside this

- A stall of 0.23 us at every backward step (dve_extra) leaves the granted clock at 1.00; so do the single waits of up to 1.2 us in ya3_only. At the turns a low clock followed: behind 4.67 us in ya3_back (1.91 us for four matmuls of 512 columns, at full clock 1.03), behind 3.80 us in the kernel before, and there at the third turn also behind 1.49 and 0.68 us close together (3.12 us for eight that take 1.89). The same wait of 2.79 us in whole_units was followed by matmuls at the low clock at 177.22 us and by matmuls at full clock at 158.69 us, so the length of the wait alone does not decide it.
- Cores of one execution differ in how much low clock they get: in the kernel before three heads take 271.2 to 273.4 us on four cores and 278.1 to 278.2 on the other four, with the same program. Without the waits at the turns the spread is 0.3 us (ya3_only).
- In a string of pieces with nothing else on DMA a piece of 512 KB took 2.5 us [rows 4], but five issued together beside other traffic took 22 us until the last had landed.
